# The order of a convolution's taps in the prompt mixer of a two-layer decoder step

**Profile.** The page is one execution under the profiler, slowest core; times in us unless marked ns, Lnnn a source line. Parts: engine busy times, 40 slices in busy tenths (PEclk is TensorE's granted clock), DMA queues, the critical chain, the costliest instruction groups (busy, mean ns, idle before and its releaser), DMA issues.

```text
span 2527.9 us, 38575 instructions; the slowest of 8 cores (2514.1 to 2527.9 us)
## 1 busy us (share of the span) xinstructions
PE 2050.0 (81%) x12706; PEld 1096.1 (43%) x12706; DVE 1105.3 (44%) x2618; ACT 927.8 (37%) x2118; POOL 620.6 (25%) x886
## 2 busy tenths in 40 slices
PE   3788874567885999999958888675678779999998
PEld 2455542233433544545435555432334344545453
DVE  2577774457434121121336777643574332120306
ACT  2565652254436211212035565413545361202033
POOL 3232330110004423324132333202000142415051
PEclk8798986779997999999979898776789889999999
DMA  9200037566446131401070000575554441404013
GB/s 217 42 1 2 1 60 140 151 196 209 135 139 100 26 50 18 65 3 17 1 115 1 1 2 1 101 159 146 197 184 158 117 77 17 67 1 68 1 18 134
DMA packets 120779, 198.18 MB, mean 78 GB/s; under 512 B 11110, under 2 KB 73510, under 8 KB 120588
## 3 DMA queue, kind: packets, MB, share of 16 engines
q0 software_dynamic: 49120, 63.74, 16.2%
q1 hardware_dynamic: 69164, 127.79, 15.9%
q10 hardware_dynamic: 2304, 4.20, 0.6%
HBM read 237.54 MB, written 22.04 MB: 103 GB/s over the span
## 4 chain that ended last, share of the span: by engine, by line
PE 61%; DVE 14%; issue 8%; DMA 7%; ACT 5%; POOL 2%; another core or an unknown queue 1%; ACTq 1%; DVEq 1%; SPq 0%; POOLq 0%
PE PS L2037 19%; PE PS L2022 17%; PE PS L684 5%; PE PS L1606 4%; PE PS L1624 3%; DVE hn L462 3%; DVE cacc L857 3%; PE PS L472 2%; DMA Win<-w_in 1%; DMA KV<-ck 1%; PE PS L525 1%; PE PS L537 1%; DVE KV L1920 1%; PE PS L1719 1%; ACT hn L449 1%
## 5 line engine op out<-in xcount | busy, mean ns | idle before, releaser
L2037 PE MATMUL PS<-Wdn,aT 128*128 128x512 bf16 (+1 forms) x2176 | 471.7, 379 | 14.8 <-POOL aT L2147 14.8
L2096 DVE TENSOR_TENSOR xP<-PS,xP 128x512 f32<-128x512 f32 x256 | 176.9, 691 | 680.8 <-PE PS L2037 680.8
L2022 PE MATMUL PS<-hfT,Wup 128*128 128x416 bf16 (+1 forms) x2560 | 460.7, 342 | 1.8 <-ACT hfT L479 1.8
L2063 ACT ACTIVATE rl<-PS 128x416 f32<-128x416 f32 (+1 forms) x320 | 164.5, 514 | 635.8 <-PE PS L2022 633.4
L2022 PEld LDWEIGHTS PS<-hfT,Wup 128*128 128x128 bf16 x2560 | 250.8, 99 | 200.3 <-issue 12.0
L2037 PEld LDWEIGHTS PS<-Wdn,aT 128*128 128x128 bf16 (+1 forms) x2176 | 210.7, 97 | 275.0 <-issue 21.1
L2147 POOL TENSOR_TENSOR aT<-rl 128x416 bf16<-128x416 f32 (+1 forms) x320 | 281.6, 881 | 156.4 <-ACT rl L2063 156.0
L472 PE MATMUL PS<-identb,hn 128*128 128x128 bf16 (+1 forms) x848 | 99.9, 253 | 178.9 <-DVE hn L462 122.3
L2118 POOL DMA_DIRECT2D Wup<-w_up x16 | 14.9, 935 | 687.8 <-DVEq L431 448.8
L472 PEld LDWEIGHTS PS<-identb,hn 128*128 128x128 bf16 (+1 forms) x848 | 65.8, 112 | 227.0 <-issue 222.4
L684 PE MATMUL PS<-Wout,hT 128*128 128x512 bf16 x512 | 146.9, 441 | 0.0
(11 more groups left out here) (312 smaller groups left out, 2862.1 us busy)
## 6 DMA issues: line engine op xcount, KB each, us to landing
KV<-ck SPq DMA_DIRECT2D x32, 1024.0 KB, 7.4
KV<-cv SPq DMA_DIRECT2D x32, 1024.0 KB, 5.0
qb<-hqd SPq DMA_DIRECT2D x32, 512.0 KB, 5.0
Wup<-w_up POOLq DMA_DIRECT2D x16, 1024.0 KB, 10.8
Wdn<-w_down POOLq DMA_DIRECT2D x16, 1024.0 KB, 19.5
xP<-xp SPq DMA_DIRECT2D x8, 1024.0 KB, 18.1
Win<-w_in POOLq DMA_DIRECT2D x8, 1024.0 KB, 29.1
y_p<-yo SPq DMA_DIRECT2D x16, 512.0 KB, 2.6
```

The costliest lines, as they stand in the source:

```text
L2022: ins = e.matmul(ps[:, 0:t1 - t0], lhsT=Wup[:, c % 3, kk, fc * 128:(fc + 1) * 128], rhs=hfT[:, kk, t0:t1], start=kk == 0, stop=kk == 7)
L2037: ins = e.matmul(ps[0:rows, :], lhsT=aT[:, fc, j * 128:j * 128 + rows], rhs=Wdn[:, (2 * fq + fc // 4) % 3, fc % 4, hf * 512:(hf + 1) * 512 ...
L2063: e.activation(out=rl[:, q % 2, 0:t1 - t0], in_=PS[:, i % 6, 0:t1 - t0], func=AF.Relu).then_inc(s_ff[i % 6], 1)
L2096: e.tensor_tensor(out=xv, in0=PS[0:ffn_rows(j), i % 6, :], in1=xv, op=ALU.add).then_inc(s_ff[i % 6], 1)
```

**Starting point.**

| | before |
|---|---|
| device time, median of 3 runs | 2540.32 us (2535.33 to 2545.74) |
| span of the profiled execution, slowest core (core 3) | 2527.9 us (cores: 2514.1 to 2527.9) |
| TensorE busy, share of the span | 2050.0 us, 81% |
| VectorE busy | 1105.3 us, 44% |
| ScalarE busy | 927.8 us, 37% |
| GpSimd busy | 620.6 us, 25% |
| mean granted TensorE clock, core 3 | 0.896 |
| VectorE busy in the stretches 35 to 420 us and 1370 to 1700 us (mixers) | 476.8 of 715 us |
| TensorE busy in the same stretches | 553.7 of 715 us |
| line 857 (the taps) in the chain that ended last, whole span | 3% |

**Reference program.**

```python
def _causal_conv(x_ext, w, b, S):
    out = b
    for j in range(ML_CONV):                 # 4 taps
        out = out + x_ext[:, j:j + S] * w[j]
    return out

z_gm, xm, o_pre, ig_pre, fg_pre = jnp.split(h @ w_in, [c0, c1, c2, c3], axis=-1)
x_ext = jnp.concatenate([conv_buf.astype(xm.dtype), xm], axis=1)
conv_act = jax.nn.silu(_causal_conv(x_ext, ml_conv_w, ml_conv_b, S))
q = jnp.einsum('bshd,hde->bshe', heads(conv_act), ml_wq)
k = jnp.einsum('bshd,hde->bshe', heads(conv_act), ml_wk) * (ML_HEAD_DIM ** -0.5)
```

**Modification.** Before, VectorE made the three additions of one channel block in a row, each waiting for the one before, and then those of the pair's other block. After, it goes tap by tap and alternates between the two blocks, and each addition waits only for the addition two places back (the same block's last one). Number, size and operands of the instructions are the same, and so are the semaphore and its count when a pair is finished.

```diff
-            def conv(cc):
-                acc = cacc[:, cc, :]
+            def conv(c):
                 for jj in range(3):
-                    if jj > 0:
-                        e.wait_ge(s_cv, 12 * G + 3 * cc + jj)
-                    e.scalar_tensor_tensor(out=acc, in0=xmT[:, cc, jj:jj + GW], scalar=pcol[:, jj * 4 + cc:jj * 4 + cc + 1],
-                                           in1=acc, op0=ALU.mult, op1=ALU.add).then_inc(s_cv, 1)
+                    for cc in (2 * c, 2 * c + 1):
+                        acc = cacc[:, cc, :]
+                        if jj > 0:
+                            e.wait_ge(s_cv, 12 * G + 6 * c + 2 * jj - 1 + cc % 2)
+                        e.scalar_tensor_tensor(out=acc, in0=xmT[:, cc, jj:jj + GW], scalar=pcol[:, jj * 4 + cc:jj * 4 + cc + 1],
+                                               in1=acc, op0=ALU.mult, op1=ALU.add).then_inc(s_cv, 1)
...
             emptied(RX)
             conv(0)
+            yield
+            emptied(RX + 1)
             conv(1)
-            yield
-            emptied(RX + 1)
-            conv(2)
-            conv(3)
             yield
```

More of the change, by code:

```diff
@@ L876, in dve_mixA @@
             conv(0)
-            conv(1)
             yield
             emptied(RX + 1)
-            conv(2)
-            conv(3)
+            conv(1)
             yield
```

**Forecast.** The prediction took VectorE to set the pace through the prompt mixer's convolution stretch; 21 us from 28 blocks plus 1.5 us from first groups gave 22.5 us, taking 2540.3 to about 2518 us, range 2510 to 2531.

**Outcome.** Faster: a run takes 0.85% less time than it did.

| | before | after |
|---|---|---|
| device time, median | 2537.82 us | 2513.95 us |
| ratio | 1 | 0.9915, 95% interval 0.9891 to 0.9939 |
| span of the profiled execution, slowest core | 2527.9 us | 2508.6 us |
| mean span of the eight cores | 2521.7 us | 2499.7 us |
| VectorE busy | 1105.3 us | 1100.5 us |

What follows compares the result with a forecast made beforehand.

Steps and rivals of the forecast that it cites:

- The predicted mechanism: In the prompt mixer's convolution, alternating taps turns four dependent steps of 0.59 us per block into free steps of 0.39 us.
- its price for a block of six taps: VectorE's six convolution taps per block were to fall from 3.14 us to about 2.38 us, 0.76 us less.
- VectorE sets the pace of that part of a group: Prompt mixer, convolution through norm scaling: VectorE paces it, with TensorE idle 2.05 and 2.16 us until VectorE delivers.
- The first pair's term: First six convolution taps of a group on VectorE: counted at the general saving of 0.76 us per block.
- The first groups' term: Four blocks in each layer's first group, counted at half because VectorE has less to do there: 1.5 us.
- The sum of 22.5 us: Whole saving over 32 blocks: 21 us from 28 counted whole, 1.5 us from those of each layer's first group.
- The rival that TensorE alone sets the period and swallows the saving: TensorE sets the group's period, idle times merely move, time stays at about 2538 us; chance of same time 0.15.

**Why the prediction was right in its time, and where its steps were off.**

**The main cause: VectorE no longer waits for the tap that it has just issued.** A tap is one 128x256 addition of the convolution; six of them make a pair of channel blocks, and a group of 256 tokens has two pairs. A tap that waits for the one just before it starts 0.58 to 0.59 us after that one's start; one that waits for nothing so recent starts after 0.40 us. The change turns four dependent steps of every six into free ones. With the order of the change kept and a wait on the preceding tap put back at every step, the steps were 0.58 to 0.59 us again, and the kernel took 1.0022 times (1.0007 to 1.0036) the time of before, where the change takes 0.9915 times (0.9891 to 0.9939). The predicted mechanism is this one, and its price for a block of six taps, 3.14 us falling to about 2.38, was measured at 3.14 and 2.37 us for the second pair.

The Trainium skill's page "VectorE: DVE Perf Modes", section "The DRAIN you can't avoid", says that a next instruction that is not held may start before the full drain of the one before. The trace agrees: steps of 0.40 us between taps that last 0.47 us. The same section reports eight copies with a semaphore after each as no slower than with one at the end. Here a semaphore is signalled after every tap in both orders; what costs 0.19 us a step is waiting on the newest one.

**VectorE sets the pace of that part of a group, as predicted.** VectorE's stretch from a group's first tap to the second scaled numerator (the mLSTM product that TensorE waits for) fell from 20.04 to 18.72 us, the part behind it, where TensorE works through its matmuls, from 20.65 to 20.44 us, and the period from 40.69 to 39.15. With only the first pair of channel blocks alternating the time ratio was 0.9966 (0.9951 to 0.9982), with only the second 0.9942 (0.9926 to 0.9959); the two add up to the whole (8.9 and 13.4 us by mean span, against 22.0 for both).

**The first pair's term was mis-sized, and by two amounts that nearly cancel.** The prediction took 0.76 us for each pair, 1.52 us a group. The second pair gave 0.77. The first gave 1.37 us on its taps, since the fifth tap, which used to take 1.09 us beside GpSimd's 128x1024 cast, is now over before the cast starts; and then 0.81 us was given back, because the cast had moved onto a 128x4 product of VectorE's critical stretch, which went from 0.16 to 0.97 us. The prediction took its price from a second pair and set it for both, though the profile before had two signs that the first differs: a block of 3.82 us beside one of 3.22 with the same six instructions, and a mean of 531 ns for taps of mostly 0.48 us. It has no term for GpSimd. With the cast moved behind the stretch, the product was back at 0.17 us and the time at 0.9862 times that of before (0.9843 to 0.9882), half a per cent below the change.

**The first groups' term gave nothing.** In each layer's first group, which runs alone, the prediction counted half the saving, 1.5 us in all. By the mean of the cores its twelve taps did go from 6.97 to 5.62 us, but the time from its first tap to the second group's first tap went from 55.44 to 56.41 us in the first layer and stayed at 33.67 us in the second. VectorE has idle time there in any case (36.6 us in the first layer and 14.8 us in the second, before), and it grew to 37.9 and 15.2 us. The waits that grew most were those for GpSimd's norm factors, from 6.0 to 7.5 us ahead of the value norm in the first layer and from 0.5 to 1.7 us ahead of the scaling of the next norm in the second; the wait for ScalarE's tanh did not grow (14.6 and 14.5 us in the first layer). Why the first layer lost a microsecond was not tried.

**A part came from a side that the prediction did not have, TensorE's clock.** The part of the period behind VectorE's stretch became 0.21 us shorter, and time at the clock's lower level (1.2 GHz) fell from 9.3 to 6.8 us a group. It is not the main cause: with only the first pair alternating, TensorE stayed at half speed for 9.4 us a group, and VectorE's 0.55 us came through. The traces also allow a comparison at an equal clock. Groups with 10.2 us at the lower level had a period of 40.79 us before and 39.69 after, groups with 3.4 us one of 40.03 and 38.62. In the change the stretch is the same in both kinds (18.73 and 18.70 us), and the part behind it is 20.96 us in the first and 19.92 in the second. Before, 83 of 96 groups were of the first kind and 13 of the second; after, 48 and 48. An estimate from these means: with the mix of before, the period would have fallen by 1.15 us, and the other 0.39 of the 1.54 us go with the clock. At equal mix the part behind the stretch would even be 0.17 us longer than before. Why the clock stays up in more groups, and what those 0.17 us are, were not tried.

The sum of 22.5 us was near the measured 21.6, but not term by term, and part of that is luck. VectorE's own terms, 1.37 and 0.77 less 0.81, are 1.33 us a group (its stretch fell by 1.32), where the prediction has 1.52; what fell behind the stretch made the period's fall 1.54 us. The first pair's larger gain on its taps and the clock's share on one side, and the 0.81 us given back and the first groups' term on the other, nearly cancel. The rival that TensorE alone sets the period and swallows the saving fell: TensorE's idle times of 2.05 and 2.16 us before are 2.03 and 2.36 us after, and both come 1.30 us earlier in the group.

**What to carry to other kernels.**

Where VectorE runs a chain of short dependent instructions on the critical path, put an independent one between each two; read the price from the trace as the start-to-start step with the dependence (0.585 us here) less the step without (0.40 us). Look at it only where the engine has no idle time behind it: the same saving was worth nothing in the first group. When the same instruction has two durations in one trace, look at the other engine that shares its memory access before the sum is made, since whatever shortens one engine's work moves the collision, here onto a small product; taking the cast off it brought half a per cent.

**What the runs showed of the hardware.**

- VectorE instructions with two SBUF inputs that follow each other without gaps kept GpSimd out for all six of them: its 128x4 operation took 2.63 us, and 0.65 us once the taps had gaps of 0.1 us, in the same order and on the same data. The reverse was seen too: a 128x4 product issued 0.14 us after the start of GpSimd's 1.10 us cast took 0.97 us and ended with it (218.81 and 218.80 us). The Trainium skill's page "SBUF — State Buffer", section "Who interferes with whom", states that a VectorE instruction with two SBUF inputs contends with a GpSimd instruction that reads SBUF, and it calls the ports that they share an exclusive lock. The trace agrees in both directions, with the 2.63 us on GpSimd and the 0.97 us on VectorE.
- The length of the half-speed stretch of TensorE's clock alternated from group to group after the change, 10.2 and 3.4 us, on all eight cores, and with it the group's period, 39.8 and 38.7 us on the slowest core. A period taken from a single group would have been wrong by half a microsecond.
